# Reordering one slot of a joint stage: two delta-rule chains and a windowed-attention head, half a slot apart

## What was changed

Nothing is added or removed; three engines do the parts of a slot in a new order, and the second chain's `dl_state` goes between mask and maximum on DVE. On PE the first chain's `dl_new` and `dl_rest` stand around the local fill, and the second chain's around the weights' transpose and the scores. ACT and DVE follow that order; `sw_weights` now stands ahead of `sw_out`.

```diff
@@ joint_pe
             for s in range(SLOTS):
                 sw_fills, dl_fills = fills_in(s)
                 dl_new(pe, s, 0)
-                dl_new(pe, s, 1)
-                dl_rest(pe, s, 0)
-                dl_rest(pe, s, 1)
                 for fill in sw_fills:
                     fill_pe(pe, fill)
+                dl_rest(pe, s, 0)
+                dl_new(pe, s, 1)
                 if s:
                     sw_wflip(pe, s - 1)
                 sw_scores(pe, s)
+                dl_rest(pe, s, 1)
                 for fill in dl_fills:
                     fill_pe(pe, fill)
                 if s:
@@ joint_act
                 sw_fills, dl_fills = fills_in(s)
-                dl_out(act, s, 0)
-                dl_out(act, s, 1)
                 for fill in sw_fills:
                     fill_act(act, fill)
+                dl_out(act, s, 0)
                 if s:
                     sw_wT(act, s - 1)
+                dl_out(act, s, 1)
                 for fill in dl_fills:
                     fill_act(act, fill)
@@ joint_dve
                 dl_value(dve, s, 0)
-                dl_value(dve, s, 1)
                 if s == 0:
                     dve.wait_ge(sem("piece_used"), HO.p0)
                     zero_blocks(dve, 1)
                     dve.wait_ge(sem("sw_mask_in"), 16)
                 if s == SLOTS - 3:
                     out_factor(dve, chain, 0, slice(0, DN_V - CT))
+                if s:
+                    sw_weights(dve, chain, s - 1)
                 if s >= 2:
                     sw_out(dve, s - 2)
-                if s:
-                    sw_weights(dve, chain, s - 1)
                 if n < STEPS - 1:
                     dl_state(dve, s, 0)
-                    dl_state(dve, s, 1)
+                dl_value(dve, s, 1)
                 if s == SLOTS - 2:
                     out_scale(dve, 1)
...
                     sw_mask_max(dve, chain, s, tail_parts)
                 else:
-                    sw_mask_max(dve, chain, s)
+                    sw_mask_max(dve, chain, s, lambda: n < STEPS - 1 and dl_state(dve, s, 1))
```

## The program it belongs to

```python
def step(state, inp):                    # gated_delta_chunked, one chunk of one head
    q_c, k_c, u_c, w_c, g_c, qk_c = inp
    v_new = u_c - einsum('bhck,bhkv->bhcv', w_c, state)
    o = einsum(q_c * exp(g_c), state) + einsum('bhij,bhjv->bhiv', qk_c, v_new)
    state = state * exp(g_last) + einsum(k_c * exp(g_last - g_c), v_new)
    return state, o
...
sc = einsum('brhnqc,brhnkc->brhnqk', qs, kb) * dh ** -0.5   # dilated_window_group
sc = where(valid, sc, -inf)
p = exp(sc - max(sc))
num = einsum('brhnqk,brhnkc->brhnqc', p, vb)
...
return concatenate([y_a, y_b], -1) @ w_out                  # hybrid_layer
```

## Baseline

| what | value |
|---|---|
| median of 3 runs | 2914.86 us (2914.2 to 2916.37) |
| the profiled execution's own time | 2916.72 us |
| its span | 2914.9 us |
| granted TensorE clock, mean over the span | 0.992 |
| PE busy | 2804.3 us, 96% |
| DVE, ACT, POOL busy | 1766.2, 1234.9, 168.9 us |

### One profiled run, no edit

The page is one execution under the profiler, slowest core; times in us unless marked ns, Lnnn a source line. Parts: engine busy times, 40 slices in busy tenths (PEclk is TensorE's granted clock), DMA queues, the critical chain, the costliest instruction groups (busy, mean ns, idle before and its releaser), DMA issues.

```text
span 2914.9 us, 34309 instructions
## 1 busy us (share of the span) xinstructions
PE 2804.3 (96%) x13474; PEld 2288.9 (79%) x13474; DVE 1766.2 (61%) x1959; ACT 1234.9 (42%) x1345; POOL 168.9 (6%) x340
## 2 busy tenths in 40 slices
PE   6899998899999999999999999998899999999998
PEld 2587875687888888888888888888788888888887
DVE  2586777875655555555665567975745455545554
ACT  4232216644444434435465443434644444434333
POOL 0000215100000000000000000015300000000000
PEclk9999999999999999999999999999999999999999
DMA  9798975784545565546657776666266555556554
GB/s 391 283 334 277 330 266 176 244 308 145 187 160 189 197 219 189 171 161 212 222 201 242 244 232 218 221 190 203 87 190 206 191 189 188 176 196 201 165 173 152
DMA packets 348574, 621.44 MB, mean 213 GB/s; under 512 B 49792, under 2 KB 102672, under 8 KB 340896
## 3 DMA queue, kind: packets, MB, share of 16 engines
q1 hardware_dynamic: 311568, 586.76, 60.1%
q10 hardware_dynamic: 36880, 32.94, 3.4%
HBM read 590.64 MB, written 29.00 MB: 213 GB/s over the span
## 4 chain that ended last, share of the span: by engine, by line
PE 89%; DVE 4%; ACT 2%; DMA 2%; issue 1%; SPq 0%; POOL 0%; ACTq 0%; DVEq 0%; POOLq 0%
PE ps L309 23%; PE ps L311 23%; PE ps L310 23%; PE ps L1187 3%; PE ps L1188 3%; PE ps L1189 3%; PE ps L1470 1%; PE ps L414 1%; DVE w_lo L958 1%; DMA ctx_in<-in_ctx 1%; PE ps L1857 1%; DMA raw<-in_pack_ada 1%; DVE w_lo L271 1%; PE ps L1457 0%; PE ps L2891 0%
## 5 line engine op out<-in xcount | busy, mean ns | idle before, releaser
L271 DVE TENSOR_TENSOR w_lo<-raw,w_hi 128x2048 fp32r<-128x2048 f32 (+3 forms) x428 | 894.6, 2098 | 673.6 <-ACT w_hi L264 672.3
L264 ACT ACTIVATE w_hi<-raw 128x2048 fp32r<-128x2048 f32 (+3 forms) x428 | 747.3, 1757 | 733.5 <-PE ps L311 687.6
L309 PE MATMUL ps<-w_hi,a_hi 128*128 128x512 f32 x2240 | 876.9, 391 | 3.4 <-DVE a_lo L795 2.7
L311 PE MATMUL ps<-w_hi,a_lo 128*128 128x512 f32 x2240 | 872.3, 389 | 0.0
L310 PE MATMUL ps<-w_lo,a_hi 128*128 128x512 f32 x2240 | 871.6, 389 | 0.0
L309 PEld LDWEIGHTS ps<-w_hi,a_hi 128*128 128x128 f32 x2240 | 420.5, 188 | 90.2 <-DVE a_lo L795 3.3
L311 PEld LDWEIGHTS ps<-w_hi,a_lo 128*128 128x128 f32 x2240 | 420.4, 188 | 87.8
L310 PEld LDWEIGHTS ps<-w_lo,a_hi 128*128 128x128 f32 x2240 | 420.7, 188 | 85.9
L309 PE MATMUL ps<-w_hi,b_hi 128*128 128x512 f32 x796 | 312.3, 392 | 3.7 <-DVE b_lo L834 3.7
L310 PE MATMUL ps<-w_lo,b_hi 128*128 128x512 f32 x796 | 310.2, 390 | 0.0
L311 PE MATMUL ps<-w_hi,b_lo 128*128 128x512 f32 x796 | 310.2, 390 | 0.0
(11 more groups left out here) (373 smaller groups left out, 2775.2 us busy)
## 6 DMA issues: line engine op xcount, KB each, us to landing
raw<-in_hyb_w_in SPq DMA_DIRECT2D x96, 1024.0 KB, 5.9
raw<-in_sc_w_in SPq DMA_DIRECT2D x96, 1024.0 KB, 5.1
raw<-in_w_up SPq DMA_DIRECT2D x88, 1024.0 KB, 5.0
raw<-in_pack_ada SPq DMA_DIRECT2D x96, 512.0 KB, 6.1
raw<-in_w_down SPq DMA_DIRECT2D x48, 768.0 KB, 4.4
raw<-in_w_in SPq DMA_DIRECT2D x24, 1024.0 KB, 7.6
raw<-in_hyb_w_out SPq DMA_DIRECT2D x32, 768.0 KB, 4.5
raw<-in_sc_w_out SPq DMA_DIRECT2D x32, 768.0 KB, 4.5
```

The lines of the kernel that those rows point to most:

```text
L264: nc.scalar.activation(w_hi[s][:, 0:n_k, 0:ncols], raw[s][:, 0:n_k, 0:ncols], ACT.Copy).then_inc(sem("hi_done"), 1)
L271: nc.vector.tensor_tensor(w_lo[s][:, 0:n_k, 0:ncols], raw[s][:, 0:n_k, 0:ncols], w_hi[s][:, 0:n_k, 0:ncols].bitcast(F32), ALU.subtract).th ...
L309: nc.tensor.matmul(o, h, w_hi[s][:, k, 0:ncols], start=kt == 0, stop=False)
L311: last = nc.tensor.matmul(o, l, w_hi[s][:, k, 0:ncols], start=False, stop=kt == L.groups[-1][0] + L.groups[-1][1] - 1)
```

## Expected

TensorE (PE) was taken as the bound, 89% of the span. Slots 0 to 3 +3.25, 4 to 7 +3.45, 8 to 11 +4.25, 12 to HO +4.6 sum to +15.55 on 2914.86: 2930.4 us, range 2918.5 to 2937.5.

## Timing with the edit

The edit cost 0.59% of the run time.

The changed kernel took **2932.91 us** (median of four runs, 2927.73 to 2936.14), the kernel before beside it 2914.53 (four runs, 2911.06 to 2916.37): a ratio of 1.0059, 95% interval 1.0047 to 1.0071. So it is slower by 18.4 us; the forecast was 2930.4, within 2918.5 to 2937.5.

What follows compares the result with a forecast made beforehand.

Steps and rivals of the forecast that it cites:

- Slots 4, 8 and 12: Slots where the change does what it is for: slot 4 ends after 5.15 us instead of 5.7, slot 12 likewise.
- The flip waits: PE's flip of the local weights waits for sw_weights or sw_out in slots 5, 7, 13, 14, 15: 0.8, 0.7, 2.7, 0.4, 0.6.
- The walk: The forecast's method: stepping through the engine queues of one pair of heads in the new order; joint stage +15.55 us.
- rope on PE's path: PE's local fill waits for POOL's rope in slots 2, 6 and 10: 2.2, 2.5 and 3.3 us.
- Rival (a): Rope is in time in slots 2, 6 and 10, leaving +8.45 us, 2923.3; chance 0.12.
- the clock: PE's granted clock behind the longest new waits (2.2 to 3.3 us): assumed not to fall, nothing added to the sum.
- Rival (b): The clock falls in the four longest waits, 1.15 us more each: +20.15 us, 2935.0; chance 0.10.
- PE's own work: PE's work in the rest of the stage: taken as unaltered by the change, no instruction added or removed.
- waits for copies in slots 5 and 7: Rest(0) on PE waits for its v_new copy: 0.6 us in slot 5, 0.35 in slot 7.
- The tail: Slots 12 to 15 and the hand-over to HO: HO starts near 32.9 us against 28.30, +4.6.
- The prize: PE's weight loads wait 5.2 and 1.8 us for v_new copies in the stage: about 7 us, 0.24%, to collect.
- rival (d): Faster: each chain's copy is covered by the other's work, the 5.2 and 1.8 us vanish, 2907.9; chance 0.06.

Runs made afterwards that it cites:

- e4_tail_old: Changed kernel with slots 12 to 15 back in the order of before, on PE, ACT and DVE: 2925.12 us, ratio 1.0033.
- e3_state_late: Changed kernel with the second chain's dl_state moved from between mask and maximum to behind the next slot's first v_new copy: 2932.48 us, ratio 1.0057.
- e10_rope_early: Changed kernel with loads and rope of local heads 4 and 6 ahead of the next pair's scaling, on SP and POOL: 2926.55 us, ratio 1.0034.
- e11_early_fill: Changed kernel with sw_out ahead of sw_weights, exponential ahead of squares, early rope of heads 4 and 6, old order from slot 12: 2920.00 us, ratio 1.0014.
- the tail kernels: Two kernels: changed kernel with old order in slots 12 to 15, 2925.12 us; changed order in slots 12 to 15 alone, 2923.86 us.
- the mended kernels: Changed kernel with sw_out first, exponential first, early rope and old order from slot 12, 2920.00 us; the same with slots 0 to 3 old too, 2916.94 us.

## Review

### Why the prediction was right, and which of its terms were not

- **The direction and the size** came out: +15.55 us forecast for the stage, +16.7 measured, and 18.4 by the medians; the 1.7 between the two are less than what executions differ by ahead of the stage. The waits that it named are there, but the sum came so near by luck too: errors balance in it, and they must be told apart.
- **Slots 4, 8 and 12** gain as walked (5.15 forecast; 5.22, 5.23 and 5.22 measured), and they are the only ones.
- **The flip waits** were walked well: slot 5 0.8 forecast and 1.09 measured, slot 7 0.7 and 0.35, slot 13 2.7 and 2.35, slot 14 0.4 and 0.47, slot 15 0.6 and 0.27. Their cause in the odd slots, the exponential behind the squares, is shown by the kernel with the exponential first; sw_out first took nearly all of them away too (0.26 left in slots 3 to 11), so it takes both to make them. The walk put some of it on sw_out and did not see that sw_out's new place costs in every slot: the kernel with sw_out first had 3.7 us of flip waits less.
- **The term that failed downwards is rope on PE's path**: 2.2, 2.5 and 3.3 forecast for slots 2, 6 and 10, 8.0 in all; measured were 0.2, 0.79 and 1.98, some 3.0. In slot 6 rope ended 19.2 us after sw_out, not 20.2, and PE arrived later, because slot 5 took 8.08 instead of 7.65. In slot 2 the walk was better than it looks: PE came late to the fill because slot 0 had lost its clock. Where slot 0 kept it, PE waited for rope, and slots 0 to 2 took about as long:

  | kernel | slot 0 | its clock | wait for rope in slot 2 | slots 0 to 2 |
  |---|---|---|---|---|
  | changed | 8.85 | 0.81 | 0.2 | 25.56 |
  | e4_tail_old | 8.84 | 0.81 | 0.18 | 25.62 |
  | e3_state_late | 7.33 | 1.00 | 1.53 | 25.97 |
  | e10_rope_early | 7.33 | 1.00 | 1.75 | 26.02 |

  Rival (a), rope in time, was thus nearly right in slot 6 of this execution, in slot 2 only by the slow clock, and wrong in slot 10. The mechanism stands: with rope moved ahead the waits of slots 6 and 10 went. Its size swings from execution to execution: other kernels waited 2.28 in slot 2 or 2.61 in slot 6.
- **The term that failed upwards is the clock**, held at nothing: "My longest new waits (2.2 to 3.3) are nearer the first, so the sum holds nothing for it." It took 4.7 us in the stage. Rival (b) asked 1.15 for each of four waits; of those four only slots 10 and 13 had it, at 1.6 and 1.4, and slot 0 had it too, at 1.7, where bank waits that before also had were packed closer. Slot 0's was paid in place of the wait for rope in slot 2, so some 3.0 us of it made the stage longer; without these the walk's 15.55 stands against 13.7. The step that failed is the reading of the earlier trace rows: one idle time of 2.15 us at full clock was taken as a bound, and it is not one, since slot 10's clock fell after 1.98.
- **A term put at nothing without a row is PE's own work**, "which the change doesn't alter". The six odd slots from 1 to 11 were each 0.4 to 0.5 us busier on PE than before, 3.0 in all, and slots 2, 4, 6 and 8 each 0.1 to 0.2 less. In e11_early_fill, at full clock throughout, the same matmuls took 104.7 us in the stage instead of 102.6. The ends of matmuls are modelled, so short waits can lie in this; what it is made of stays open. The walk had waits for copies in slots 5 and 7 in its place (0.6 and 0.35), of which PE's table shows none there.
- **The tail**: 4.6 forecast, 6.4 measured; 1.4 of the 1.8 between them is slot 13's clock. That it is the change's own, not carried in, is shown by the tail kernels.
- **The prize** was put at 7 us by the weight loads' waits of the earlier trace rows. Those overlap running matmuls: PE's own waits at the same lines were 3.5 us in the stage, 1.1 of it in slots 4 to 11. So rival (d) could by these waits have won 3.5 us and not 7; the mended kernels ended at 1.0014 and 1.0000.
- What stays open: why slot 0's clock fell in some executions (the changed kernel, the one with the old tail, the one with the exponential first) and stayed in others with the same order in slot 0; the runs tell only that it does.

### What to carry to other kernels

When two chains are moved apart so that one covers the other's latency, first look at PE's own waits, not at those of its weight loads: here the cover could win 1.1 us in eight slots, and the helper chains (exponential, weights, output combine, rope) had been ready in time in the old order, rope with 1.5 us to spare. Moving a step forward on the busiest engine shortens its slack by that much, so each producer's end must be laid beside its new place, and the order on the producing engines moved with it. A forecast sum that comes out right is still to be checked term by term, and terms that share a path are not to be added up one by one: time lost to the clock in slot 0 came off the wait in slot 2.

### What was not expected of the hardware

The granted clock does not follow from the length of one idle time alone. After about 2 us it fell in slot 6 of one execution (1.99 us, 0.59 in the window behind) and stayed at 1.00 in slot 10 of the same (1.98 us); at HO's start it stayed after 3.38 us in that kernel and fell after 1.87 in the one with the old tail (0.61 over the 4.4 us behind). The Trainium skill, TensorE: Matmul & The Clock Gate, section "HAM oscillation — how this bites in real kernels", describes waits in a loop after which each burst begins cold; the trace agrees in part, since slots 10 and 13 of the changed kernel began so, but of the two equal waits above only one did.

Inside the stage the fourteen executions look more regular than that pair: behind every single wait of PE from 0.9 to 1.89 us the clock stayed at 1.00 (slot 0's fell behind several shorter ones), behind those of 1.96 to 1.99 it fell in three of six, and behind all eight from 2.28 to 2.61 it fell. Behind the stage this did not hold: at HO's start the clock fell after 1.86 and 1.87 us in four kernels and stayed at 1.00 after 3.12 and 3.38 in two, and at the flip behind that it stayed after 2.11 to 2.15 in four. What decides beside the length stays open. A second point is how cheaply it can be avoided: ten 128-column transposes, 1.3 us of useless work in slot 13's wait, kept the clock at 1.00, and the slot took 9.16 us instead of 10.72.
